# Products of ones between scale pieces, a copy moved from VectorE to ScalarE, and gate sums four steps earlier

## The diff under test

Three edits. After each of the first four `ada` calls TensorE runs 8, 10, 8 and 6 products of ones, whose results nothing reads. The four copies to `qnope` are issued by ScalarE and no longer by VectorE, with a semaphore of their own, and GpSimd's subtraction for `ctokL`, one instruction of 1280 columns, becomes five of 256. The four gate pieces are loaded earlier in the stream and summed in steps 7 to 10 in place of 11 to 14. The other edits renumber the waits.

```diff
@@ -74,6 +74,7 @@
 NR = 5
 NH = 4
 WARM_UP = 14
+WARM_BETWEEN = (8, 10, 8, 6)
 XB = 4
 
 QUADS, QUAD = 4, P // 4
@@ -88,8 +89,8 @@
 HALVED = ("mm", 0)
 UNIT_PIECES = {"gm": 2, "gp": 2, "mp": 2, "mm": 2, "pp": 2, "pm": 1, "mix": 1, "wo": 4, "gate": 0}
 RAW_KINDS = ("scale", "shift", "x", "qn", "qr", "kb", "mix", "gate")
-GATE_AFTER = {("gm", 3): 0, ("pm", 2): 1, ("pm", 3): 2, ("mm", 0): 3}
-GATE_STEPS = (11, 12, 13, 14)
+GATE_AFTER = {("mp", 0): 0, ("pm", 1): 1, ("gm", 2): 2, ("mp", 1): 3}
+GATE_STEPS = (7, 8, 9, 10)
 LATE_STEP = 12
 
 FIRST_PIECES = [("scale", 0), ("scale", 1), ("scale", 2), ("scale", 3), ("x", 0), ("shift", 0), ("x", 1), ("x", 2),
@@ -442,6 +443,7 @@
         t_ps = sem("t_ps")
         t_hi = sem("t_hi")
         t_free = sem("t_free")
+        qn_free = sem("qn_free")
         win_ps = sem("win_ps")
         win_free = sem("win_free")
         w_ps = sem("w_ps")
@@ -548,6 +550,10 @@
                 return zTH[:], zTL[:]
             return [t[:, 4 * n:4 * n + 4, :] for t in ((zpTH, zpTL) if kind == "zpT" else (yTH, yTL))]
 
+        def t_freed(n):
+
+            return n + 1 - sum(1 for u in T_USES[:n + 1] if u[0] == "qn")
+
         def s_bank(b):
             return psS[:, b * BANK:(b + 1) * BANK]
 
@@ -658,7 +664,10 @@
             low(("u", 0))
             low(("u", 1))
             pool.wait_ge(ctokH_rdy, 1)
-            nc.gpsimd.tensor_tensor(ctokL[:], cn[:], ctokH[:].bitcast(F32), ALU.subtract).then_inc(ctokL_rdy, 1)
+            for t in range(0, NKT, 2):
+                last = nc.gpsimd.tensor_tensor(ctokL[:, t:t + 2, :], cn[:, t:t + 2, :],
+                                               ctokH[:, t:t + 2, :].bitcast(F32), ALU.subtract)
+            last.then_inc(ctokL_rdy, 1)
             half = HEADS // 2
             pool.wait_ge(q2H_rdy, 1)
             nc.gpsimd.tensor_tensor(q2[:, 0:half, 1, :], qr[:, 0:half, :], q2[:, 0:half, 0, :].bitcast(F32),
@@ -794,12 +803,23 @@
                                  ).then_inc(qrms_rdy, 1)
             windowed(0)
             high(("u", 1))
+
+            def query(n):
+
+                act.wait_ge(t_ps, T_AT["qn", n] + 1)
+                copy(qnope[:, 4 * n:4 * n + 4, :], psT[T_AT["qn", n] % 2][:].rearrange("p (a n) -> p a n", n=P)
+                     ).then_inc(qn_free, 1)
+
+            query(0)
             act.wait_ge(kv_rdy, 1)
             nc.scalar.activation(lsq[:], kv[:, :, 0:KVL], ACT.Square).then_inc(lsq_rdy, 1)
+            query(1)
             act.wait_ge(lss_rdy, 1)
             nc.scalar.activation(lrms[:], lss[:], ACT.Sqrt, scale=1.0 / KVL, bias=eps[:, 0:1]).then_inc(lrms_rdy, 1)
             act.wait_ge(cn_rdy, 1)
             copy(ctokH[:], cn[:]).then_inc(ctokH_rdy, 1)
+            query(2)
+            query(3)
             for u in range(L_KR):
                 latents_out(u)
             act.wait_ge(kr_rdy, 1)
@@ -1087,34 +1107,24 @@
             tt(kv[:, 0:XT, :], kv[:, 0:XT, :], kvb[:, 0:1, :].to_broadcast([P, XT, KVW]), ALU.add)
             tt(kv[:, XT:, :], kv[:, XT:, :], kvb[:, 1:2, :].to_broadcast([P, CT, KVW]), ALU.add).then_inc(kv_rdy, 1)
 
-            def query(n):
-
-                dve.wait_ge(t_ps, T_AT["qn", n] + 1)
-                nc.vector.tensor_copy(qnope[:, 4 * n:4 * n + 4, :],
-                                      psT[T_AT["qn", n] % 2][:].rearrange("p (a n) -> p a n", n=P)).then_inc(t_free, 1)
-
             def branch_in(g):
                 dve.wait_ge(w_ps, W_AT["u", g] + 1)
                 ts(pooled[:, g * GD:(g + 1) * GD], bank(("u", g))[:, 0:GD], cinv[:, g:g + 1], None, ALU.mult
                    ).then_inc(w_free, 1)
 
-            query(0)
             dve.wait_ge(lsq_rdy, 1)
             nc.vector.tensor_reduce(lss[:], lsq[:], AX_X, ALU.add).then_inc(lss_rdy, 1)
-            query(1)
             dve.wait_ge(kv_rdy, 1)
             dve.wait_ge(lrms_rdy, 1)
             settle(nc.vector.reciprocal(lrstd[:], lrms[:]))
             tt(cn[:], kv[:, :, 0:KVL], lrstd[:].unsqueeze(2).to_broadcast([P, NKT, KVL]), ALU.mult).then_inc(cn_rdy, 1)
             dve.wait_ge(tab_in, 32)
             branch_in(0)
-            query(2)
             first, second = kv[:, 0:XT, KVL:KVL + RH], kv[:, 0:XT, KVL + RH:KVW]
             tt(rtmp[:, 0], first, kcs[:, 0], ALU.mult)
             tt(rtmp[:, 1], second, kcs[:, 1], ALU.mult)
             tt(rtmp[:, 2], second, kcs[:, 0], ALU.mult)
             settle(tt(rtmp[:, 3], first, kcs[:, 1], ALU.mult))
-            query(3)
             tt(kr[:, 0:XT, 0:RH], rtmp[:, 0], rtmp[:, 1], ALU.subtract)
             tt(kr[:, 0:XT, RH:ROPE], rtmp[:, 2], rtmp[:, 3], ALU.add)
             nc.vector.tensor_copy(kr[:, XT:, :], kv[:, XT:, KVL:KVW]).then_inc(kr_rdy, 1)
@@ -1358,8 +1368,11 @@
             def t_bank(n):
 
                 if n >= 2:
-                    before = n - 4 if n - 2 in T_ELSEWHERE else n - 2
-                    pe.wait_ge(t_free, before + 1)
+                    old = n - 4 if n - 2 in T_ELSEWHERE else n - 2
+                    if old < T_PT and T_USES[old][0] == "qn":
+                        pe.wait_ge(qn_free, T_USES[old][1] + 1)
+                    else:
+                        pe.wait_ge(t_free, t_freed(old))
                 return psT[n % 2]
 
             def l_bank(u):
@@ -1399,11 +1412,17 @@
                     turn_rows(m - 1)
 
 
+            def warm(n):
+
+                for _ in range(n):
+                    mm(psT[1][:, 0:P], ones[:].to_broadcast([P, P]), ones[:].to_broadcast([P, P]), start=True,
+                       stop=True)
+
             pe.wait_ge(ones_rdy, 1)
-            for _ in range(WARM_UP):
-                mm(psT[1][:, 0:P], ones[:].to_broadcast([P, P]), ones[:].to_broadcast([P, P]), start=True, stop=True)
+            warm(WARM_UP)
             for m in range(4):
                 ada(m)
+                warm(WARM_BETWEEN[m])
 
             def latents_of(t):
 
@@ -1456,7 +1475,7 @@
                 if n == 4:
                     pe.wait_ge(w_free, W_AT["qr", 1] + 1)
                 if n in (6, 7):
-                    pe.wait_ge(t_free, T_AT["q2", n - 4] + 1)
+                    pe.wait_ge(t_free, t_freed(T_AT["q2", n - 4]))
                 ps = window_bank(n)
                 for i in range(2):
                     kt = n % 4 * 2 + i
@@ -1565,7 +1584,7 @@
             wait_raw(pe, p)
             for n in range(HEADS // 4):
                 ps = l_bank(L_Q + n)
-                pe.wait_ge(t_free, T_AT["qn", n] + 1)
+                pe.wait_ge(qn_free, n + 1)
                 for i in range(4):
                     h = 4 * n + i
                     last = mm(ps[:, i * P:(i + 1) * P], raw(p)[:, h * KVL:(h + 1) * KVL], qnope[:, h, :], start=True,
@@ -1589,7 +1608,7 @@
                 else:
                     pe.wait_ge(l_act, L_END)
                     pe.wait_ge(l_dve, l_dve_count(L_END - 1))
-                    pe.wait_ge(t_free, T_AT["q2", HEADS // 4 - 1] + 1)
+                    pe.wait_ge(t_free, t_freed(T_AT["q2", HEADS // 4 - 1]))
                 for c0, c1 in S_CHUNKS:
                     out, c = psS[:, c0:c1], slice(c0, c1)
                     mm(out, qtH[:, h, :], cTH[:, c], start=True, stop=False)
@@ -1614,7 +1633,7 @@
 
             def values(pair):
 
-                pe.wait_ge(t_free, T_PT + 6 * (pair + 1))
+                pe.wait_ge(t_free, t_freed(T_PT + 6 * (pair + 1) - 1))
                 if pair:
                     pe.wait_ge(olat_rdy, pair)
                 else:
```

## The program it belongs to

```
shift, scale, gate = split(silu(c) @ ada_w + ada_b)        # the same from c_ctx for the context tokens
h = rms_norm(x, norm_g) * (1 + scale) + shift
u, g_pool, q_a, kv_a, g_mla, m_pool, m_mla = split(h @ w_in)
q_nope, q_rope = heads(rms_norm(q_a, q_norm_g) @ w_qb)     # 16 heads, 128 + 64 columns
c_kv, k_rope = kv_a                                        # 128 latents + 64 columns
k_nope, v = heads(rms_norm(c_kv, kv_norm_g) @ w_kvb)
p = softmax((q_nope k_nope + rope(q_rope) rope(k_rope)) * scale)      # 1024 latent + 256 context keys
y_mla  = ((p @ v) * silu(g_mla)) @ w_proj_mla
y_pool = (pool_mix(u) * silu(g_pool)) @ w_proj_pool
y = (sigmoid(m_pool) * y_pool + sigmoid(m_mla) * y_mla) @ w_out
out = rms_norm(x + gate * y, final_g)
```

## Where the time went without the edit

| what | value |
|---|---|
| time, median of 3 runs | 347.11 us (346.83 to 347.36) |
| the profiled execution's own time | 347.52 us |
| its span on the slowest core (the others from 340.5) | 345.8 us |
| TensorE busy | 313.7 us (91%) |
| VectorE busy | 225.4 us (65%) |
| ScalarE busy | 192.6 us (56%) |
| GpSimd busy | 146.4 us (42%) |
| moved by transfers | 73.04 MB, mean 211 GB/s |
| chain that ended last, by engine | TensorE 67%, VectorE 14%, transfers 10% |

### Profiler output for the unedited kernel

The page is one execution under the profiler, slowest core; times in us unless marked ns, Lnnn a source line. Parts: engine busy times, 40 slices in busy tenths (PEclk is TensorE's granted clock), DMA queues, the critical chain, the costliest instruction groups (busy, mean ns, idle before and its releaser), DMA issues.

```text
span 345.8 us, 5033 instructions; the slowest of 8 cores (340.5 to 345.8 us)
## 1 busy us (share of the span) xinstructions
PE 313.7 (91%) x1964; PEld 270.4 (78%) x1964; DVE 225.4 (65%) x330; ACT 192.6 (56%) x269; POOL 146.4 (42%) x106
## 2 busy tenths in 40 slices
PE   7379899999969999999999999999999799899692
PEld 6149878889848878789888898898888789687492
DVE  0135888848996936965654657555369569774975
ACT  3127775927359837465747656746363733846523
POOL 1000300564605655853255415513541687089900
PEclk9656999999989999999999999999999989999998
DMA  7999799960829479864662773655634969282901
GB/s 209 326 325 310 230 279 322 290 245 1 293 76 268 156 260 311 295 207 148 175 250 92 245 211 127 208 214 176 213 128 133 344 201 272 118 258 116 354 4 61
DMA packets 11768, 73.04 MB, mean 211 GB/s; under 512 B 1568, under 2 KB 1696, under 8 KB 3552
## 3 DMA queue, kind: packets, MB, share of 16 engines
q1 hardware_dynamic: 11600, 72.18, 63.8%
q0 software_dynamic: 144, 0.52, 0.7%
HBM read 72.18 MB, written 0.52 MB: 210 GB/s over the span
## 4 chain that ended last, share of the span: by engine, by line
PE 67%; DVE 14%; DMA 10%; ACT 3%; issue 3%; POOL 2%; SPq 1%; DVEq 0%; ACTq 0%
DMA wraw<-in_xk 8%; PE psW L260 8%; PE psW L262 7%; PE psW L261 7%; PE psT L1349 7%; PE psW L1419 4%; DVE wlo L580 3%; PE psS L1598 2%; PE psS L1597 2%; PE psS L1596 2%; PE psS L1599 2%; PE psS L1595 2%; DMA wraw<-in_stream 2%; PE psO L262 2%; PE psO L261 2%
## 5 line engine op out<-in xcount | busy, mean ns | idle before, releaser
L580 POOL TENSOR_TENSOR wlo<-wraw,whi 128x512 fp32r<-128x512 f32 x96 | 137.2, 1461 | 129.8 <-ACT whi L676 129.8
L676 ACT ACTIVATE whi<-wraw 128x2048 fp32r<-128x2048 f32 x41 | 78.3, 1915 | 10.2 <-DMA wraw<-in_stream 9.4
L580 DVE TENSOR_TENSOR wlo<-wraw,whi 128x2048 fp32r<-128x2048 f32 x17 | 41.6, 2450 | 19.3 <-ACT whi L676 19.3
L933 DVE TENSOR_TENSOR ptL<-psT,ptH 128x512 fp32r<-128x512 f32 (+1 forms) x48 | 27.2, 593 | 22.9 <-ACT ptH L676 22.9
L260 PE MATMUL psW<-whi,hTH 128*128 128x512 f32 (+1 forms) x88 | 35.4, 403 | 3.1 <-POOL wlo L580 1.9
L676 ACT ACTIVATE ptH<-psT 128x512 fp32r<-128x512 f32 (+1 forms) x48 | 23.5, 525 | 23.5 <-PE psT L1349 23.5
L262 PE MATMUL psW<-whi,hTL 128*128 128x512 f32 (+1 forms) x88 | 34.0, 387 | 0.0
L261 PE MATMUL psW<-wlo,hTH 128*128 128x512 f32 (+1 forms) x88 | 34.0, 386 | 0.0
L1180 DVE TENSOR_REDUCE nmax<-psS 128x1 f32<-128x1280 f32 x16 | 23.8, 1488 | 13.1 <-PE psS L1599 13.1
L829 ACT ACTIVATE E<-psS,nmax 128x1280 f32<-128x1280 f32 x16 | 21.3, 1331 | 12.2 <-DVE nmax L1180 12.1
L1349 PE MATMUL psT<-ident,E 128*128 128x128 f32 x160 | 23.1, 276 | 1.5 <-DVE ptL L933 1.5
(11 more groups left out here) (246 smaller groups left out, 753.2 us busy)
## 6 DMA issues: line engine op xcount, KB each, us to landing
wraw<-in_stream SPq DMA_DIRECT2D x58, 1024.0 KB, 6.8
wraw<-in_xk SPq DMA_DIRECT2D x5, 1024.0 KB, 16.3
row<-in_rows SPq DMA_DIRECT2D x6, 256.0 KB, 8.6
wv<-in_wv SPq DMA_DIRECT2D x1, 1024.0 KB, 11.3
wkv<-in_wkv SPq DMA_DIRECT2D x1, 768.0 KB, 11.3
win<-in_win POOLq DMA_DIRECT2D x1, 512.0 KB, 6.6
gate<-in_gate_b SPq DMA_DIRECT2D x1, 512.0 KB, 10.7
xo<-in_xk SPq DMA_DIRECT2D x1, 512.0 KB, 7.0
```

Source lines behind the costliest of these rows:

```text
L580: last = engine.tensor_tensor(lo(p)[:, cols], raw(p)[:, cols], hi(p)[:, cols].bitcast(F32), ALU.subtract)
L676: return nc.scalar.activation(out, x, ACT.Copy, scale=scale)
L933: return tt(out, x, h.bitcast(F32), ALU.subtract)
```

## Measured

The edit cost 7.7% of the run time.

The changed kernel takes 375.63 us (median of 5 runs, 375.10 to 384.46) against 347.36 us before (346.83 to 372.12): the ratio is 1.077, 95% interval 1.0719 to 1.0821, about 28 us slower.

What follows compares the result with a forecast made beforehand. The prediction asked what TensorE waits for in three stages: 1.3 us at the start, 2.5 in the middle and 1.8 at the end sum to 5.6 us, 347.1 to 341.5 us, between 337.5 and 345.5 us.

Steps and rivals of the forecast that it cites:

- the ring of five slots and VectorE get tighter: Steps 7 to 10, with two weight pieces each: part of the 5.0 us comes back as waits, leaving 1.8 us.
- The slower way it named: Steps 7 to 10: late VectorE costs TensorE about 2 us a step, start gains nothing; 349 us, slower chance 0.10.
- The end's gain: Around the old gate sums: TensorE's idle times and lower clock, 5.0 us in all, 1.8 us counted after the move.
- The middle: Path to the rotary products: over 3 us off VectorE, at most 2.95 us of TensorE idle time; 2.5 us counted.
- The start: 10 to 30 us: products of ones hold TensorE's clock while scale pieces arrive; 2.0 us get through, halved to 1.3 us.

## Afterwards

### Why the prediction was wrong

The prediction of 341.5 us, against 375.63 us measured, failed at one step above all: that moving the gate sums to steps 7 to 10 would cost some waits and still win 1.8 us net. The move cost 33.0 us between the row maxima of steps 7 and 11 (46.3 us before, 79.3 us after, mean of the cores) and won 3.8 us behind them.

**The main cause** is the slot, not the sum. A gate piece sits in a ring of five slots, and its slot comes free only when VectorE has summed it, at the end of its step. With a gate piece and two weight pieces in a step, the load five places behind it is the second weight piece of the next step, and VectorE itself, as its next instruction, wants the low part of that very piece. So the load starts when it is already wanted. SyncE issues the loads in order, so this one also holds back the two loads behind it whose slots are already free: three loads go out together, and the last lands 13.55 us later. VectorE and ScalarE, both in order, stand at those pieces with the next step's turned weights behind them, and TensorE waits three times, 29.0 us in all, 11.8 us at the longest, and partly comes back at a lower granted clock (0.51 to 0.78 in four of the stretches of 10 us). With the gate pieces and sums put back and the other two edits kept, the stretch takes 46.3 us as before, and the kernel 347.66 us; with the gate moved alone, on the kernel before, it takes 77.9 us.

The moment of release carries most of it. With each sum made a step earlier, and every load and all of VectorE's work as they are, SyncE's wait for the sums fell from 71.5 to 5.0 us on one core, and 22.2 us came back (78.7 to 56.5 us, on four cores). VectorE's work carries little. With the sums cut to 64 of 1024 columns, and slots and loads as they are, 27.0 of the 33.0 us remained; with full sums of a resident tile, and no gate pieces loaded, 2.4 us. The 3.6 us between are within what the cores of one kernel differ by in this stretch (75.0 to 81.7 us) and are not assigned. With the release one step earlier 10.2 us of the loss stay. VectorE's work is 2.4 of them; how the other 7.8 divide between slots that still come late and the four megabytes moved into these steps is not shown.

**The step in the reasoning.** The prediction said that "the ring of five slots and VectorE get tighter" and took 3.2 us off for it, from 5.0 to 1.8. It judged the ring as a whole, and never wrote down who takes a gate piece's slot. The trace of before had the price of that link, once, in the chain that ended last: a gate sum, then a load, ScalarE's high part and GpSimd's low part, one behind the other, 16.4 us in all.

```profile
259.63 2.21 DVE gacc L1265
261.85 7.30 DMA wraw<-in_stream
269.18 1.92 ACT whi L676
271.17 5.00 POOL wlo L580 x4
```

Before the change there were two steps in which to hide that, and TensorE waited 1.9 us for it; behind the change there is no step between.

**The slower way it named,** VectorE late by a gate sum and about 2 us of TensorE in each step, 349 us, had the wrong mechanism. The low parts were late, but because VectorE stood waiting for the load, not because it summed: the sums alone measure 2.4 us in all four steps together.

**The end's gain** was there: the waits and the lower clock around the old place were sized at 5.0 us, and steps 11 to 15 became 3.8 us shorter on average, from 39.5 to 35.7 us.

**The middle** came out in size, 2.5 us forecast and 2.5 measured, but only in part by the mechanism named, so the close figure is partly luck. The forecast rested on two copies of some 0.69 us taken off VectorE, and on cutting the subtraction beside which a product had taken 3.17 us. From TensorE's product with the shift, where the start ends, to the first row maximum the mean of the cores went from 50.7 to 48.3 us (50.75 to 48.29); with the products of ones alone it was 51.1 us. Of this, 1.4 us were won before VectorE's first rotary product (23.5 to 22.1 us behind the shift product), by the copy ahead of it and by a normalizing product that had taken 2.6 us on five cores and 1.5 us on three, and now took 1.5 us on all. The rotary stretch itself went only from 5.7 to 5.6 us, although a copy had left it: a single product of 3.17 us became several instructions of 0.75 to 0.96 us, and GpSimd's subtraction went from 3.08 to 4.47 us. A last 1.0 us came from a term that the prediction did not name. TensorE had waited 2.2 to 2.7 us for this stage, and on five of the eight cores its granted clock then fell (0.87 and 0.56 in the 6 us from 98 us on the slowest core); there the work from VectorE's rotary products of the queries to the first low part of `qt` took 6.5 to 6.6 us, on the other three 5.0 us. Now TensorE waits 1.3 us, keeps a granted clock of 1.00 on every core, and that work takes 5.0 us on all. No run has the copies or the cut subtraction alone.

The Trainium skill, page "GPSIMD Engine Reference", section "Specifications", says that GpSimd shares its way to SBUF with VectorE and contends with VectorE instructions that read two inputs from SBUF. The traces agree: such a product of 256 columns takes 0.41 us alone, 3.17 us beside one subtraction of 1280 columns, and mostly 0.85 to 0.96 us beside five of 256.

**The start** was put at 1.3 us and gave none: from 67.35 us to 67.54 us at the shift product, mean of the cores. The 1.3 us were also a slip of arithmetic, since half of the 2.0 us counted is 1.0. The clock did rise in the first 30 us (on one core from 0.57 and 0.50 to 1.00 and 1.00), but there the third token tile then waited 2.39 us for its transfer and began at 31.95 in place of 32.75 us. The prediction saw that bound and still let 2.0 us through; on this core 0.8 us got through to that tile. On another core the clock fell all the same, to 0.50, so that the 8 products of ones ahead of the last scale piece took 3.76 us, and that piece was used at 24.67 in place of 21.69 us, 0.7 us of which came from the piece before it. Alone, the products of ones made no measurable difference: ratio 1.0022 (0.9973 to 1.0071).

### What to carry to other kernels

When a piece with a consumer of its own is put into a ring of buffers, write down for each such piece which load takes its slot next, when that load is wanted, and on which engine the release stands in program order. If the engine that gives the slot back needs that load as its next thing, every round costs a full load, and loads issued in order make it several, as here; a ring that is fine on average says nothing of this. The sums by themselves were cheap (2.4 us here), so such data may do better outside the ring; no run here kept the gate's weights and did that. A release one step ahead took back 22.2 us, and still left 10.2.

### What the runs showed of the hardware

Three loads of 1 MB issued within 1.5 us on one core, with the other cores running the same program, moved at 231 to 271 GB/s with the transfer engines busy for 0.95 of the time, and the last landed 13.55 us after its issue; a load behind the same kind of wait before the change took 7.30 us. Products of ones to hold the clock are no free filler: where the granted clock had fallen to 0.50, 8 of them took 3.76 us, against 2.03 us at 1.00, and stood in front of the real work. And cutting a GpSimd instruction of 3.08 us in five did not shorten the stretch in which VectorE ran beside it (5.7 us before with a copy in it, 5.6 us after without): the five took 4.47 us, and the delay of one VectorE product was spread over several.
